# Three low-part weight chunks formed by an accumulating DMA in a hybrid mixer kernel

## The edit

For chunks 28, 29 and 30 (the last branch's gate chunks but the first) VectorE no longer makes the low part. ScalarE, after `w_hi`, writes the negated high part into `w_lo`: a copy of `raw` with scale -1, rounded to fp32r. GpSimd then issues a DMA that adds `raw` onto `w_lo`, in its loop of additions, where the chunk before has its first gate product ready. SyncE waits for that DMA, and adds to `lo_ready` in VectorE's place, when it comes to the load of chunk c + 2.

```diff
--- before.py
+++ after.py
@@ -98,6 +98,8 @@
     acc_chunks(w_out, 0, KT, 0)
     MIXER_CHUNKS = len(chunks)
     PROJ_AT = [c for c in range(MIXER_CHUNKS) if chunks[c][0] == "proj"]
+
+    ADDED = [c for c in range(MIXER_CHUNKS) if chunks[c][0] == "rows" and chunks[c][4][:2] == ("gate", N_BRANCH - 1)][1:]
     PAIRS = [D_FF // CW // 2, (D_FF // CW + 1) // 2]
     FF_PART = CT * PAIRS[0]
     HIDDEN = CT * max(PAIRS)
@@ -492,7 +494,7 @@
             i = c - part_at[part]
             return part * PAIRS[0] + i // 2, i % 2
 
-        names = """raw0 raw1 hi_ready lo_ready acc_chunks filled taken0 taken1
+        names = """raw0 raw1 hi_ready lo_ready minus_high low_added acc_chunks filled taken0 taken1
             x0 x1s x2 x3 vec_in ws_in gb_in pw_in gain_in x_back const_made corr_made tril_made
             squares_summed var_ready root_ready dve_step pool_step act_step
             rstd_ready h_scaled h_last_scaled h_turned h_hi_ready h_lo_ready vec_turned ws_ready ws_turned
@@ -582,6 +584,10 @@
                 _, src, nk, cols, _ = chunks[c]
                 if c in (part_at[1], part_at[1] + 1):
                     sp.wait_ge(lo_ready, (FT1, F22)[c - part_at[1]] + 1)
+                elif c - 2 in ADDED:
+                    sp.wait_ge(S["low_added"], 16 * (ADDED.index(c - 2) + 1))
+                    sp.wait_ge(lo_ready, c - 2)
+                    sp.sem_inc(lo_ready, 1)
                 elif c >= 2:
                     sp.wait_ge(lo_ready, c - 1)
                 dst = raw[:, c % 2, 0:nk * cols].rearrange("p (k c) -> p k c", c=cols)
@@ -762,6 +768,11 @@
                     pool.wait_ge(S["gated"], y + 1)
                     if m > 1:
                         pool.wait_ge(S["proj_added"], y + 1 - KT)
+                    if m == N_BRANCH - 1 and d % CT == 0 and d // CT < len(ADDED):
+                        c = ADDED[d // CT]
+                        pool.wait_ge(S["minus_high"], d // CT + 1)
+                        pool.dma_start(w_lo[:, w_at(c):w_at(c) + CHUNK], raw[:, c % 2, :], accum_op=ALU.add)\
+                            .then_inc(S["low_added"], 16)
                     pool.tensor_tensor(merged[:, d, :], merged[:, d, :], two[:, y % 2, :], ALU.add)\
                         .then_inc(S["proj_added"], 1)
 
@@ -784,6 +795,9 @@
                     wait_used(act, before_at(c))
                 at = w_at(c) + hi_pad(c)
                 nact.activation(w_hi[:, at:at + n], raw[:, c % 2, 0:n], ACT.Copy).then_inc(hi_ready, 1)
+                if c in ADDED:
+                    nact.activation(w_lo[:, at:at + n], raw[:, c % 2, 0:n], ACT.Copy, scale=-1.0)\
+                        .then_inc(S["minus_high"], 1)
 
             def split_half(c, second):
                 n = chunks[c][2] * chunks[c][3] // 2
@@ -1324,6 +1338,8 @@
             def split(c):
 
                 n = chunks[c][2] * chunks[c][3]
+                if c - 1 in ADDED:
+                    dve.wait_ge(lo_ready, c)
                 dve.wait_ge(hi_ready, c + 1)
                 at = slice(w_at(c), w_at(c) + n)
                 high = slice(at.start + hi_pad(c), at.stop + hi_pad(c))
@@ -1666,7 +1682,7 @@
 
             for c in range(MIXER_CHUNKS):
                 kind, _, _, _, what = chunks[c]
-                if AK < c + 1 < MIXER_CHUNKS and (kind, what) != ("proj", 0) and not split_early(c + 1):
+                if AK < c + 1 < MIXER_CHUNKS and (kind, what) != ("proj", 0) and not split_early(c + 1) and c + 1 not in ADDED:
                     split(c + 1)
                 if what == "ik":
                     dve.wait_ge(S["ik_hi_ready"], 1)
```

## The program it belongs to

```python
z = h @ w_in                     # its last 4 x 1024 columns are gl, the gate logits
proj = jnp.einsum('bsnw,nwd->bsnd', o, w_branch)
gate = jax.nn.sigmoid(gl.astype(jnp.float32)).reshape(B, S, N_BRANCH, D_MODEL)
merged = jnp.sum(gate.astype(proj.dtype) * proj, axis=2)
x = x + merged @ w_out
x = x + (jax.nn.silu(h2 @ w_gate) * (h2 @ w_up)) @ w_down      # h2 = RMSNorm(x)
```

## The kernel as it stood

| | |
|---|---|
| Time, median of 3 | 766.36 us |
| The profiled execution's own time | 766.51 us |
| Its span in the profile | 764.8 us |
| PE (TensorE matmul) busy | 759.1 us, 99% |
| DVE (VectorE) busy | 563.9 us, 74% |
| ACT (ScalarE) busy | 391.2 us, 51% |
| POOL (GpSimd) busy | 102.3 us, 13% |
| The chain that ended last | PE 93%, DVE 3%, all else 1% or less |
| Granted TensorE clock, in tenths, each of 40 slices | 9 (90% or more of full speed) |
| L1330, VectorE's split, 36 times | 84.8 us, 2360 ns each |
| L786, ScalarE's split, 34 times | 65.2 us, 1923 ns each |

### One profiled run, no edit

How to read it: one execution, slowest core, us unless ns; L and a number is a source line. 1 busy time by engine, 2 the same in 40 slices (tenths; PEclk the granted TensorE clock), 3 DMA queues, 4 the chain that set the end, 5 groups by cost and what they waited for, 6 DMA issues and landing times.

```text
span 764.8 us, 11546 instructions
## 1 busy us (share of the span) xinstructions
PE 759.1 (99%) x4582; PEld 671.6 (88%) x4582; DVE 563.9 (74%) x796; ACT 391.2 (51%) x589; POOL 102.3 (13%) x126
## 2 busy tenths in 40 slices
PE   8999999999999999999999999999999999999998
PEld 8988888988888888888888899999888999999886
DVE  5535988878788966423445599889989888888991
ACT  6645546456663554544334475555554556555530
POOL 7100040457203211221220000000000000000000
PEclk9999999999999999999999999999999999999999
DMA  8362323231133123513324243337073333338202
GB/s 278 103 195 60 96 64 111 61 106 56 55 111 111 55 67 100 220 55 111 111 57 149 98 165 111 111 111 248 1 241 117 111 111 112 111 111 302 84 28 83
DMA packets 66629, 87.72 MB, mean 115 GB/s; under 512 B 1988, under 2 KB 52496, under 8 KB 66576
## 3 DMA queue, kind: packets, MB, share of 16 engines
q1 hardware_dynamic: 65680, 85.86, 34.2%
q0 software_dynamic: 752, 0.99, 0.5%
q10 hardware_dynamic: 144, 0.13, 0.1%
HBM read 81.21 MB, written 4.19 MB: 112 GB/s over the span
## 4 chain that ended last, share of the span: by engine, by line
PE 93%; DVE 3%; issue 1%; ACT 1%; POOL 1%; DMA 1%; SPq 0%; DVEq 0%; POOLq 0%
PE bank L2067 16%; PE bank L2068 16%; PE bank L2069 16%; PE bank L2513 8%; PE bank L2514 8%; PE bank L2515 8%; PE bank L2574 5%; PE bank L2578 5%; PE bank L2576 5%; PE bank L2340 1%; PE bank L2310 1%; DMA x_sb<-in_x_dram 1%; PE bank L2299 1%; PE bank L2331 1%; DVE t_lo L1806 1%
## 5 line engine op out<-in xcount | busy, mean ns | idle before, releaser
L2067 PE MATMUL bank<-h_hi,w_hi 128*128 128x512 f32 (+1 forms) x368 | 139.9, 380 | 0.1
L2069 PE MATMUL bank<-h_hi,w_lo 128*128 128x512 f32 (+1 forms) x368 | 138.2, 376 | 0.0
L2068 PE MATMUL bank<-h_lo,w_hi 128*128 128x512 f32 (+1 forms) x368 | 138.1, 375 | 0.0
L1330 DVE TENSOR_TENSOR w_lo<-raw,w_hi 128x2048 fp32r<-128x2048 f32 x36 | 84.8, 2360 | 53.8 <-ACT w_hi L786 45.8
L2513 PE MATMUL bank<-t_hi,w_hi 128*128 128x256 f32 x320 | 88.5, 277 | 0.4 <-ACT w_hi L1157 0.4
L2514 PE MATMUL bank<-t_lo,w_hi 128*128 128x256 f32 x320 | 88.3, 276 | 0.0
L2515 PE MATMUL bank<-t_hi,w_lo 128*128 128x256 f32 x320 | 88.3, 276 | 0.0
L2069 PEld LDWEIGHTS bank<-h_hi,w_lo 128*128 128x128 f32 x368 | 69.2, 188 | 12.8
L2067 PEld LDWEIGHTS bank<-h_hi,w_hi 128*128 128x128 f32 x368 | 69.2, 188 | 12.6 <-issue 0.4
L2068 PEld LDWEIGHTS bank<-h_lo,w_hi 128*128 128x128 f32 x368 | 69.3, 188 | 12.0
L786 ACT ACTIVATE w_hi<-raw 128x2048 fp32r<-128x2048 f32 x34 | 65.2, 1923 | 15.9 <-PE bank L2069 14.4
(11 more groups left out here) (305 smaller groups left out, 1801.9 us busy)
## 6 DMA issues: line engine op xcount, KB each, us to landing
raw<-in_w_in_dram SPq DMA_DIRECT2D x26, 1024.0 KB, 5.1
raw<-in_w_ffn_gate_dram SPq DMA_DIRECT2D x11, 1024.0 KB, 5.1
raw<-in_w_ffn_up_dram SPq DMA_DIRECT2D x11, 1024.0 KB, 5.1
raw<-in_w_ffn_down_dram SPq DMA_DIRECT2D x7, 1024.0 KB, 5.0
raw<-in_w_branch_dram SPq DMA_DIRECT2D x4, 1024.0 KB, 4.8
raw<-in_w_out_dram SPq DMA_DIRECT2D x4, 1024.0 KB, 4.9
b<-in_w_ffn_down_dram SPq DMA_DIRECT2D x4, 1024.0 KB, 6.8
x_sb<-in_x_dram SPq DMA_DIRECT2D x4, 512.0 KB, 6.4
```

The source lines that it names most:

```text
L1330: vec.tensor_tensor(w_lo[:, at], raw[:, c % 2, 0:n], w_hi[:, high].bitcast(F32), ALU.subtract)\
L2067: mm(dst, l_hi, r_hi, start=start, stop=False)
L2068: mm(dst, l_hi, r_lo, start=False, stop=False)
L2069: return mm(dst, l_lo, r_hi, start=False, stop=stop)
```

## A guess before measuring

The prediction took TensorE, busy for all 57 us of the last branch's gate chunks, as the bound. It summed 766.4 us, 3 x 5.5 = 16.5 us of waits and 2 us for relay and clock to about 785 us, range 772 to 802.

## Timing with the edit

The edit cost 2.0% of the run time.

The changed kernel took 782.38 us (median of 4 runs, 778.79 to 783.15) against 766.45 us for the kernel before: ratio 1.0199, 95% interval 1.0174 to 1.0223, so it is about 16 us slower. That is far outside the noise; whether it is more than 2% these four runs leave open, as the interval lies on both sides of 1.02. The profiled run is the fastest of the four, 778.79 us with a span of 776.9 us; its mean granted clock is 0.998, that of the other three is 0.991 to 0.993.

A forecast was written before the change was run, and what follows sets the result against it.

The forecast's parts named there:

- Slower: For the whole kernel, the predicted sign: slower than before the change, chance 0.94 (same 0.04, faster 0.02).
- That nothing is gained from the work taken off VectorE: Last branch's gate chunks: VectorE's three 2.29 us subtractions and ScalarE's 1.91 us copies are off the path, gaining nothing.
- The moment of the issue: GpSimd's accumulating DMA can't be issued before about 355.46 us, behind the chunk before's first gate product; later waits add up.
- The length of the transfer: The 1 MB accumulate reads source and destination, so 9.4 us like a 2 MB load; TensorE waits about 5.5 us per chunk.
- The clock and the relay: Some 2 us in all for relaying completion through SyncE and a clock perhaps granted lower after TensorE's pauses.
- The way to no loss at all: The DMA lands within 3.9 us, nothing on TensorE's path changes, time 766.4 us; the same time had chance 0.04.
- the time left: From the DMA's issue at about 355.46 us to TensorE wanting the chunk at about 359.4 us: 3.9 us.

## Review

### Why the prediction came true, and which of its terms were wrong

The forecast was 785 us with a range of 772 to 802 us; the time was 782.38 us. Its course was right: TensorE, which nothing held up before, waits for each of the three low parts. That the number came so near is luck, as two of its terms were off in opposite directions. Slower is right too; that it is by more than 2% four runs left open (ratio 1.0174 to 1.0223), and four later runs of the same kernel gave 1.0235 (1.0219 to 1.0250).

**The main cause.** The kernel is slower because the low part of three chunks comes too late for TensorE. TensorE was the bound and had no idle time in this stretch, so no work taken off VectorE could help. The DMA that adds the raw weights on the negated high part is issued behind the chunk before's first gate product (355.6 us) and lands 6.9 to 7.0 us later, at 362.6 us, while TensorE has ended the chunk before at 359.3 us. TensorE's idle time in the three waits was 9.9 us, and each chunk came 3.5 to 3.7 us late where the clock held, 10.8 us for the three. The rest of the loss is products at the lower clock behind the waits. Two runs show it from both ends. With the products of the high part put first, so that the low part was needed 3.6 us later, the kernel took 766.56 us with all DMAs and extra copies in place (before: 766.71 us). With the issue put ahead of the wait for the gate product, it took 769.14 us.

**That nothing is gained from the work taken off VectorE: right.** VectorE's three subtractions of 2.29 us were done 5 to 6 us ahead of their need, and ScalarE's three added copies of 1.90 us cost nothing, by the same 766.56 us.

**The moment of the issue: right.** 355.46 us was forecast, 355.61 us measured, and the delays did chain: each chunk's DMA hung on the delayed chunk before it.

**The length of the transfer: mis-sized.** It was set at 9.4 us, the landing of a 2 MB load, since an accumulate reads twice. It measured 6.9 us. The row taken for it was a load from HBM, and a plain 1 MB copy inside SBUF on the same queue landed in 4.2 us, where a 1 MB load takes 5.1 us. Adding makes it 2.7 us longer, where the second MB of the load made 4.3 us (9.4 less 5.1). The rate in the DMA's rows was 210 GB/s with the adding, and up to 411 and 415 GB/s in the same copy without it. So "it reads twice" fits the halved rate, but both the base (0.9 us) and the step (1.6 us) were taken too long, and a chunk came about 3.6 us late and not 5.5 us. The Trainium skill, page "DMA: Bandwidth & Descriptors", section "Anatomy of one DMA" on GpSimd's path, fits a DMA of that queue as 2.0 us plus bytes over 436 GB/s, which makes an estimate of 4.4 us for 1 MB; the trace of the plain copy agrees with 4.2 us. The Trainium skill, page "Collectives: The Full Stack", in the part on why ReduceScatter is half of AllGather, says of a ReduceScatter that its add makes it slower by needing two source reads and not by the adding itself; the halved rate here agrees. By the two pages an estimate of 2.0 + 2 x 2.4 = 6.8 us comes out, where 6.9 us was measured.

**The clock and the relay: mis-sized the other way.** 2 us were set for both. The relay of the completion through SyncE is some 0.1 us per chunk. The clock cost more, and unevenly: in a run of 778.79 us it fell to 0.50 behind one of the three waits, and its three chunks cost 3.7, 5.1 and 3.5 us; in a run of 785.15 us, with the same 9.9 us of waits and transfers of at most 7.0 us, it fell behind all three, and they cost 6.2, 6.1 and 6.1 us. So a fall cost 1.5 to 2.6 us, and the clock took 1.5 us of 12.3 us in one run and about 7.7 us of 18.6 us in the other. With 14 extra products, whose results nothing uses, put in each wait the clock stayed at 1.0 in four runs, and their times lay within 0.6 us (778.63 to 779.19 us). The forecast of 785 us was near the median because the three transfers were set at 16.5 us where they cost 10.8 us, and the clock and the relay at 2 us where about 5 us of the median's 15.9 us are left for them (an estimate: 15.9 less 10.8).

**The way to no loss at all: didn't happen, and the time left was set a little too long.** It asked for a landing within 3.9 us. The same DMA as a plain copy, which adds nothing and lands in 4.2 us, gave 769.56 us: even without the adding the place of the issue would have cost 2.9 us, and not the 0.9 us that 4.2 less 3.9 makes for three chunks. The time left was about 3.5 us: the DMA is issued at 355.61 us and not at 355.46 us, and TensorE could start the next chunk 0.23 us behind the start of its last product (358.92 us), at 359.15 us and not at 359.4 us.

### What to carry to other kernels

Before work is moved from an engine to a DMA, take the time between the earliest issue that the program order allows and the moment at which the bounding engine wants the data; busy time freed on an engine off the path is worth nothing against it. If the DMA is to stay, issue it as soon as its inputs are there, or let the consumer begin with the part that doesn't need it: here the first alone gave back all but 2.4 us of the 16 us, and the second alone all of it. Neither made the kernel faster than it was before the change. And price a wait of TensorE with the slower products behind it, in several runs, since the clock may or may not fall.

### What the runs showed of the hardware beyond what was expected

- An accumulating DMA of 1 MB inside SBUF landed in 6.9 us, the same copy without adding in 4.2 us; issuing it took GpSimd 0.88 us against 0.57 us.
- Waits of 3.2 to 3.4 us of TensorE were followed by a granted clock of 0.50 at times and at others not: one of three in one profiled run, three of three in another of the same kernel. In the first of them it held behind 3.39 us and fell behind 3.24 us. With 14 extra products (3.33 us) put into each wait the mean clock stayed at 1.0 in four runs of four, though in the profiled one 1.80 us of a wait were left idle; with 11 (2.65 us) it fell below 1.0 in two of four.
- In each of the two profiled runs with such extra products, one accumulate of three landed late, after 8.7 and 9.0 us; in the four other profiled runs that add, none took over 7.0 us. During both late ones, and during none of the other 16, a 16 KB packet that loads instructions moved, and one of the transfer's 16 closing packets came 1.3 to 1.7 us behind the others. That the load is the cause is likely; no run moved it alone.
- The view of waits put TensorE's 9.9 us down to a ScalarE copy. The true releaser was a DMA whose completion SyncE passes on, which showed only from the times of issue and landing.
